# Summing the two products of the right factor on TensorE, in the first chunk's tables

## What was changed

Before, VectorE makes the two products R0 and R02 and adds them into R0. The new kernel leaves out the addition. W2 becomes four matmuls per group in place of two, one for each pair of a left and a right term, summed in PSUM. W3 is made by a new TensorE step: identity times R0 plus identity times R02, each 128x512 in fp32, in a PSUM bank of its own, from where ScalarE casts it (before, it cast R0 from SBUF). The new step follows each W2 step, so the ring of banks moves one further there. VectorE may overwrite R0 and R02 once TensorE has read them, where before it waited for the cast.

```diff
@@ the order of the steps ahead of block 0 (w3 after each w2) and in tables(g)
         if a < 8:
             T[1] += [("ml", a, 0), ("w1", a, 0)]
-            T[3] += [("w2", a, 0)]
+            T[3] += [("w2", a, 0), ("w3", a, 0)]
             T[4] += [("ml", a, 1), ("w1", a, 1), ("pf", a)]
-            T[6] += [("w2", a, 1)]
+            T[6] += [("w2", a, 1), ("w3", a, 1)]
             T[7] += [("tsa", a)]
...
@@ pe_w2, pe_w3
         w.wait_ge(*S["r0_made"].at((g, h)))
         self.free(w, before)
         for q in range(4):
-            out, right = m.banks[b][:, q * 128:(q + 1) * 128], m.R0[h][:, q].rearrange("p t c -> p (t c)")
-            e.matmul(out, lhsT=m.Lt[h][:, q].rearrange("p t c -> p (t c)"), rhs=right, start=True, stop=False)
-            ins = e.matmul(out, lhsT=m.Lt2[h][:, q].rearrange("p t c -> p (t c)"), rhs=right, start=False, stop=True)
+            out = m.banks[b][:, q * 128:(q + 1) * 128]
+            for i, (left, right) in enumerate(((m.Lt, m.R0), (m.Lt, m.R02), (m.Lt2, m.R0), (m.Lt2, m.R02))):
+                ins = e.matmul(out, lhsT=left[h][:, q].rearrange("p t c -> p (t c)"), rhs=right[h][:, q].rearrange("p t c -> p (t c)"), start=(i == 0), stop=(i == 3))
         ins.then_inc(*S["w2_made"].up((g, h)))
+
+    def pe_w3(self, e, w, g, h, b, before):
+
+        m, S = self.m, self.S
+        w.wait_ge(*S["r0_made"].at((g, h)))
+        self.free(w, before)
+        for i, right in enumerate((m.R0, m.R02)):
+            ins = e.matmul(m.banks[b][:, 0:512], lhsT=m.identf[:], rhs=right[h][:].rearrange("p g t c -> p (g t c)"), start=(i == 0), stop=(i == 1))
+        ins.then_inc(*S["w3_made"].up((g, h)))
 
     def pe_ut(self, e, w, g, b, before):
         m, S = self.m, self.S
...
@@ act_w3
             w.wait_ge(*S["ta_stored%d" % (g % 2)].at(g - 2))
         e.copy(out=self.table("W1", g, h).rearrange("p g k -> p (g k)"), in_=m.banks[b][:, 0:512]).then_inc(*S["w1_out"].up((g, h)))
 
-    def act_w2(self, e, w, g, h, b, before):
-        m, S = self.m, self.S
-        w.wait_ge(*S["r0_made"].at((g, h)))
+    def act_w3(self, e, w, g, h, b, before):
+        m, S = self.m, self.S
+        w.wait_ge(*S["w3_made"].at((g, h)))
         if g >= 3:
             w.wait_ge(*S["y_made"].at((g - 3, h)))
             w.wait_ge(*S["tw_stored%d" % (g % 3)].at(g - 3))
-        e.copy(out=self.table("W3", g, h), in_=m.R0[h][:].rearrange("p g t c -> p g (t c)")).then_inc(*S["w3_cast"].up((g, h)))
+        e.copy(out=self.table("W3", g, h), in_=m.banks[b][:, 0:512].rearrange("p (g k) -> p g k", g=4)).then_inc(*S["w3_cast"].up((g, h)))
 
     def act_gains(self, e, w):
         m, S = self.m, self.S
...
@@ dve_ml
         w.wait_ge(*S["c_out"].at(7))
         if g:
             w.wait_ge(*S["w2_made"].at((g - 1, h)))
-            w.wait_ge(*S["w3_cast"].at((g - 1, h)))
-            w.wait_ge(*S["r0_made"].at((g - 1, h)))
+            w.wait_ge(*S["w3_made"].at((g - 1, h)))
         R0, R02 = m.R0[h], m.R02[h]
         e.tensor_tensor(out=R0[:], in0=ins_b(m.BC[2][:, gs, :], 2, 8), in1=ins_b(m.c1R[:, gs, :], 3, 16), op=ALU.mult).then_inc(*S["r0_made"].up())
-        e.tensor_tensor(out=R02[:], in0=ins_b(m.BC[3][:, gs, :], 2, 8), in1=ins_b(m.c2R[:, gs, :], 3, 16), op=ALU.mult).then_inc(*S["r0_made"].up())
-        w.wait_ge(*S["r0_made"].last())
-        e.tensor_tensor(out=R0[:], in0=R0[:], in1=R02[:], op=ALU.add).then_inc(*S["r0_made"].up((g, h)))
+        e.tensor_tensor(out=R02[:], in0=ins_b(m.BC[3][:, gs, :], 2, 8), in1=ins_b(m.c2R[:, gs, :], 3, 16), op=ALU.mult).then_inc(*S["r0_made"].up((g, h)))
 
     def dve_w2(self, e, w, g, h, b, before):
         m, S = self.m, self.S
```

More of the change, by code:

```diff
@@ L56 @@
         SHARED[_n] = "sample_" + _engine
-for _engine, _names in (("pe", "a_turned bc_turned w1_made w2_made"), ("act", "act_setup a_copied c_out p_angle p_mag p_sin q_sin w1_out w3_cast"),
+for _engine, _names in (("pe", "a_turned bc_turned w1_made w2_made w3_made"), ("act", "act_setup a_copied c_out p_angle p_mag p_sin q_sin w1_out w3_cast"),
                         ("dve", "dve_setup b_out p_frac q_frac tq_made r0_made w2_out"), ("pool", "p_made lt_made")):
@@ L636, in plan @@
         P.extend([("arow", 0), ("arow", 1), ("xq", 0, 0)] + x0[:5] + [("mp", 0), ("mq", -1), ("mxe", -1), ("mxs", -1), ("pf", 0)] + x0[5:] + [("mp", 1), ("mq", 0)])
-        P.extend(x1[:6] + [("mxe", 0), ("mxs", 0), ("arow", 2), ("pf", 1), ("ml", 0, 0), ("w1", 0, 0), ("w2", 0, 0)] + x1[6:10] + [("mqf", 0), ("ml", 0, 1), ("w1", 0, 1), ("w2", 0, 1)])
-        P.extend(x1[10:] + [("cast",)] * 4 + [("ml", 1, 0), ("w1", 1, 0), ("w2", 1, 0), ("tsa", 0), ("tsq", 0), ("mp", 2), ("arow", 3), ("ml", 1, 1), ("w1", 1, 1), ("w2", 1, 1), ("tsa", 1)])
+        P.extend(x1[:6] + [("mxe", 0), ("mxs", 0), ("arow", 2), ("pf", 1), ("ml", 0, 0), ("w1", 0, 0), ("w2", 0, 0), ("w3", 0, 0)] + x1[6:10] + [("mqf", 0), ("ml", 0, 1), ("w1", 0, 1), ("w2", 0, 1), ("w3", 0, 1)])
+        P.extend(x1[10:] + [("cast",)] * 4 + [("ml", 1, 0), ("w1", 1, 0), ("w2", 1, 0), ("w3", 1, 0), ("tsa", 0), ("tsq", 0), ("mp", 2), ("arow", 3), ("ml", 1, 1), ("w1", 1, 1), ("w2", 1, 1), ("w3", 1, 1), ("tsa", 1)])
         for g in range(8):
@@ L828, in place @@
         light = {"ut": "ut_out", "x": "x_weighed", "scan": "h_part", "y": "y_summed", "tg": "tg_out", "zt": "zo_copied", "st": "state_out",
-                 "tx": "tx_out", "kt": "kt_out", "qt": "qt_out", "sc": "s_biased", "pv": "o_normed", "ot": "ot_out", "w1": "w1_out", "w2": "w2_out"}
+                 "tx": "tx_out", "kt": "kt_out", "qt": "qt_out", "sc": "s_biased", "pv": "o_normed", "ot": "ot_out", "w1": "w1_out", "w2": "w2_out", "w3": "w3_cast"}
         heavy = {"up": "relu", "down": "mlp_added", "glu": "glu_mult", "kvq": "kvq_normed", "o": "o_added"}
@@ L1070, in pe_prompt @@
     def pe_prompt(self, e, w):
-        do = {"w1": self.pe_w1, "w2": self.pe_w2, "ut": self.pe_ut, "x": self.pe_x, "scan": self.pe_scan, "y": self.pe_y, "tg": self.pe_tg, "zt": self.pe_zt, "st": self.pe_st,
+        do = {"w1": self.pe_w1, "w2": self.pe_w2, "w3": self.pe_w3, "ut": self.pe_ut, "x": self.pe_x, "scan": self.pe_scan, "y": self.pe_y, "tg": self.pe_tg, "zt": self.pe_zt, "st": self.pe_st,
               "tx": self.pe_tx, "kt": self.pe_kt, "qt": self.pe_qt, "sc": self.pe_sc, "pv": self.pe_pv, "ot": self.pe_ot,
@@ L1287, in act_prompt @@
     def act_prompt(self, e, w):
-        do = {"mp": self.act_mp, "mxe": self.act_mxe, "mxs": self.act_mxs, "w1": self.act_w1, "w2": self.act_w2, "gains": self.act_gains, "xq": self.act_xq, "xd": self.act_xd, "xn": self.act_xn, "ut": self.act_ut, "ge": self.act_ge, "tg": self.act_tg, "zt": self.act_zt, "st": self.act_st,
+        do = {"mp": self.act_mp, "mxe": self.act_mxe, "mxs": self.act_mxs, "w1": self.act_w1, "w3": self.act_w3, "gains": self.act_gains, "xq": self.act_xq, "xd": self.act_xd, "xn": self.act_xn, "ut": self.act_ut, "ge": self.act_ge, "tg": self.act_tg, "zt": self.act_zt, "st": self.act_st,
               "ss": self.act_ss, "rs": self.act_rs, "up": self.act_up, "glu": self.act_glu_step, "kvq": self.act_kvq, "kvn": self.act_kvn,
```

## What the kernel has to compute

```python
def s5_discretize(a_re, a_im, log_dt, b_re, b_im):
    dt = jnp.exp(log_dt.astype(F32))[:, None]
    mag = jnp.exp(dt * a_re)
    ab_re = mag * jnp.cos(dt * a_im)
    ab_im = mag * jnp.sin(dt * a_im)
    ...                                  # bb_re, bb_im: B scaled by (ab - 1) / a
    return ab_re, ab_im, bb_re, bb_im

# in s5_mixer
bu_re = jnp.einsum('blgc,gnc->blgn', uf, bb_re)      # and bu_im
_, _, xr, xi = lax.associative_scan(_ssm_combine, (a_seq_re, a_seq_im, bu_re, bu_im), axis=1)
y = (jnp.einsum('blgn,gcn->blgc', xr, c_re) - jnp.einsum('blgn,gcn->blgc', xi, c_im))
```

## Baseline

| What | Value |
|---|---|
| Median of 3 runs | 3750.64 us |
| Profiled execution, its own time | 3750.63 us |
| Its span on the slowest core | 3749.1 us |
| TensorE matmul busy | 2985.8 us, 80% |
| VectorE, ScalarE, GpSimd busy | 34%, 32%, 26% |
| First four fortieths of the span, TensorE busy in tenths | 1, 3, 5, 5 |
| First four fortieths, granted TensorE clock in tenths | 9, 6, 6, 6 |
| First four fortieths, DMA engines' busy share in tenths | 6, 9, 8, 8 |
| W1's first matmul (L1093), idle before it | 110.9 us, all for GpSimd's Lt |

### Its profile

The page is one execution under the profiler, slowest core; times in us unless marked ns, Lnnn a source line. Parts: engine busy times, 40 slices in busy tenths (PEclk is TensorE's granted clock), DMA queues, the critical chain, the costliest instruction groups (busy, mean ns, idle before and its releaser), DMA issues.

```text
span 3749.1 us, 51313 instructions; the slowest of 8 cores (3711.6 to 3749.1 us)
## 1 busy us (share of the span) xinstructions
PE 2985.8 (80%) x17148; PEld 1513.6 (40%) x17148; DVE 1293.2 (34%) x2578; ACT 1208.0 (32%) x2277; POOL 981.8 (26%) x1052
## 2 busy tenths in 40 slices
PE   1355479688878889999999999999999999944555
PEld 1344234344433444444444444444444444422242
DVE  3477224334332434211354444433343432011010
ACT  4254332241224122221535252525344342111110
POOL 1344143334333444241203030312112120311110
PEclk9666689899989999999999999999999999955656
DMA  6988977979798979565543454454545444543816
GB/s 131 152 143 131 220 197 201 251 227 238 204 249 226 233 204 244 151 191 180 171 134 124 135 168 142 155 177 127 169 133 169 129 147 135 169 101 101 245 51 194
DMA packets 535502, 641.70 MB, mean 171 GB/s; under 512 B 45488, under 2 KB 475696, under 8 KB 533616
## 3 DMA queue, kind: packets, MB, share of 16 engines
q1 hardware_dynamic: 533280, 595.43, 53.8%
q0 software_dynamic: 1968, 42.99, 8.6%
HBM read 624.95 MB, written 103.19 MB: 194 GB/s over the span
## 4 chain that ended last, share of the span: by engine, by line
PE 61%; DMA 14%; SPq 9%; ACT 5%; issue 4%; DVE 4%; POOL 2%; DVEq 0%; POOLq 0%; ACTq 0%
PE bank L1203 21%; PE bank L1193 18%; DMA xst<-xp 6%; PE bank L1224 4%; PE bank L1213 4%; PE bank L1234 3%; DMA W<-wup 2%; PE bank L1261 2%; SPq L959 2%; SPq L1011 2%; SPq L1004 1%; DMA Wu<-wup 1%; DMA W<-wdn 1%; DMA Wd<-wdn 1%; PE bank L1184 1%
## 5 line engine op out<-in xcount | busy, mean ns | idle before, releaser
L1193 PE MATMUL bank<-XT,W 128*128 128x512 bf16 x4096 | 969.2, 387 | 121.0 <-ACT Hh L1449 64.7
L1816 POOL TENSOR_TENSOR Hh<-Hh 128x512 bf16<-128x512 bf16 x512 | 534.1, 1045 | 1570.4 <-ACT Hh L1449 1565.9
L1203 PE MATMUL bank<-W,Hh 128*128 128x512 bf16 x4096 | 939.7, 379 | 4.4 <-DMA W<-wdn 4.0
L1193 PEld LDWEIGHTS bank<-XT,W 128*128 128x128 bf16 x4096 | 385.7, 99 | 572.2 <-issue 186.7
L1203 PEld LDWEIGHTS bank<-W,Hh 128*128 128x128 bf16 x4096 | 382.2, 98 | 437.9 <-issue 31.3
L1449 ACT ACTIVATE Hh<-bank 128x512 bf16<-128x512 f32 x512 | 304.5, 596 | 765.7 <-PE bank L1193 763.5
L1707 DVE TENSOR_TENSOR scf<-bank,bias 128x512 f32<-128x512 f32 x248 | 169.7, 688 | 337.9 <-PE bank L1261 282.2
L1213 PE MATMUL bank<-W,XTg 128*128 128x512 bf16 x1024 | 235.9, 394 | 51.9 <-DMA W<-wglu 25.4
L1504 ACT ACTIVATE exb<-scf 128x512 bf16<-128x512 f32 x248 | 154.9, 627 | 246.3 <-DVE scf L1707 147.8
L1794 POOL TENSOR_TENSOR Zb<-tA,tB 128x512 bf16<-128x512 f32 x64 | 82.1, 1283 | 362.9 <-DVE tB L1583 337.9
L1213 PEld LDWEIGHTS bank<-W,XTg 128*128 128x128 bf16 x1024 | 102.6, 101 | 183.3 <-issue 72.3
(11 more groups left out here) (331 smaller groups left out, 3415.0 us busy)
## 6 DMA issues: line engine op xcount, KB each, us to landing
W<-wup SPq DMA_DIRECT2D x128, 1024.0 KB, 7.0
W<-wdn SPq DMA_DIRECT2D x128, 1024.0 KB, 6.6
xst<-xp SPq DMA_DIRECT2D x65, 512.0 KB, 6.6
W<-wglu SPq DMA_DIRECT2D x64, 512.0 KB, 7.3
wup<-w_up POOLq DMA_DIRECT2D x16, 1024.0 KB, 13.8
wdn<-w_down POOLq DMA_DIRECT2D x16, 1024.0 KB, 14.7
R<-xp SPq DMA_DIRECT2D x8, 2048.0 KB, 13.8
sR<-R SPq DMA_DIRECT2D x8, 2048.0 KB, 12.6
```

The costliest lines, as they stand in the source:

```text
L1193: ins = e.matmul(m.banks[b][:, 0:512], lhsT=W[:, kt, (ft % 4) * 128:(ft % 4 + 1) * 128], rhs=m.XT[:, kt, :], start=(kt == 0), stop=(kt == 7))
L1203: ins = e.matmul(m.banks[b][:, 0:512], lhsT=m.Hh[:, ft, r * 128:(r + 1) * 128], rhs=W[:, f, :], start=(ft == 0), stop=(ft == 31))
L1816: e.tensor_tensor(out=m.Hh[:, ft, :], in0=m.Hh[:, ft, :], in1=m.Hh[:, ft, :], op=ALU.mult).then_inc(*S["squared"].up((l, u, ft)))
```

## Forecast, written ahead of the run

No engine was taken as full; engines hand work on in order in the first chunk. 26 us over six blocks plus about 4 for group 1, less 5 to 8 in the tail, gave 23 us: 3773 us, range 3755 to 3802.

## Timing with the edit

Slower: a run takes 0.8% more time than it did.

| | Before | Changed |
|---|---|---|
| Median of 17 runs each | 3759.64 us | 3797.15 us |
| Ratio, with its 95% interval | 1 | 1.008 [1.0055, 1.0105] |
| Profiled execution | 3750.63 us | 3777.13 us |
| Mean span of the eight cores in it | 3729.3 us | 3760.0 us |

The change made the kernel slower by 0.8%, about 30 us. The ratio leaves disturbed runs out on both sides, which the medians do not; it is the figure to go by, and puts the changed kernel at about 3781 us against the 3751 us of before.

A forecast was written before the change was run, and what follows sets the result against it.

The forecast's parts named there:

- The rival cause: Table building, first chunk: W3's further PSUM bank and ScalarE's cast waiting for TensorE cost the time; no chance given.
- VectorE's sum: First chunk's blocks: removing this 0.7 us instruction, twice a block, saves 0.7 us in the first half block.
- The addition: TensorE, each half block: added W2 and W3 matmuls take 7 us at the lower clock, about 3.5 at the higher.
- count in the first half: First half block: VectorE waits for W2, then follows x directly, so about 3.5 us less 0.7 saved gives 2.8 us.
- hidden in the second: Second half block: VectorE took W2 after x came, so about 1.9 of 3.5 us is hidden, leaving 1.6 us.
- the clock would rise in the longer run of matmuls: TensorE, first half block: the addition then costs about 3.5 us; if the clock stays low, time is near 3815 us.
- the tables made ahead of the blocks: Group 1, before the six blocks that build tables: about 4 us added.
- The tail: Part waiting on table stores and weight loads in DMA queues: may give back 5 to 8 us.
- the six blocks: First chunk's blocks that build tables: 4.4 us each, 26 us in all.
- The strongest way to the other side: Tail: later DMA waits absorb nearly the whole delay, VectorE and GpSimd gain from the missing sum: 3748 us, not slower.

## Looking back

### Why the prediction was right, and where its terms were off

The forecast was 3773 us, 0.6% over the 3751 us of before, with a range up to 3802 us. The measured ratio is 1.008 [1.0055, 1.0105], which is about 3781 us, and the median 3797 us.

The main cause is the one forecast. In the first chunk, where tables are built between steps of the scan, the added fp32 matmuls run on TensorE ahead of x, the step that multiplies the input with W1's table. VectorE, GpSimd, the next W1 and the scan all wait for x in turn, in a chain that no engine fills. The way from the start of W2 to x grew from 3.54 to 7.38 us in the first half of a block and from 2.13 to 5.67 us in the second, and the making of the tables took 294.7 us in place of 267.5 us. With W3's matmuls alone it was 10.1 us longer than before, with W2's added matmuls alone 10.7 us. A block took 35.8 us before and takes 39.7 us with the change, in the mean of the cores. With all of the change, but W3 moved behind x, it took 37.5 us, and with W2's added matmuls but no W3 on TensorE at all 37.4 us. With W2 and W3 both moved behind x the kernel took 3736 us, and the kernel before with its W2 moved in the same way took 3737 us. The rival cause, W3's way through PSUM and ScalarE's cast, cost nothing that shows: it is all there in the kernel whose blocks took 37.5 us.

- **VectorE's sum was said to save 0.7 us a block, in the first half only.** With the sum alone taken away the tables' stretch was 11.0 us shorter and the kernel 0.26% faster. The direct 0.7 us was about right (0.8 us between W1 and W2); the step that failed was to give the other sum, which runs when VectorE has time to spare, no value. It runs beside GpSimd's making of Lt, whose second instruction took 1.50 us with it and 1.04 us without. The saving is 1.2 us in a typical first half. The Trainium skill, "GPSIMD Engine Reference", section "Specifications", says that GpSimd shares its SBUF interfaces with VectorE and contends there with VectorE instructions that have two SBUF inputs; by that rule the sum is such an instruction, and these two durations agree.
- **The addition was said to be about 3.5 us in each half block.** It was 3.8 us in the first half and 3.5 us in the second, in the mean of all cores.
- **All of it was said to count in the first half, and 1.9 us to be hidden in the second.** The second half came out close: from x to the next W1 it took 1.6 us less than before, and the half block grew by 1.7 us where 1.6 us was forecast. The first half grew by 2.2 us where 2.8 us was forecast. There GpSimd's shorter Lt gave back 0.45 us, and another 0.4 us was hidden after all: VectorE weights W2 while W3 runs, where before this weighting stood between x and VectorE's work on x (which began 0.99 us after x's start before and 0.56 us now, in a block of one core). Together that made 4.4 us a block in the forecast and 3.8 us in the traces (21.0 us over 5.5 blocks).
- **That the clock would rise in the longer run of matmuls** was right on six cores: W3's matmuls took 1.88 us there in every block, and in a first half block of core 1 the granted clock went from 0.51 to 1.00 within W2. With either part of the addition alone the rise came later in the run or hardly (granted clock 0.58 and 0.55 from W2 to x, 0.79 with both). Over the kernel without the sum, either part alone made the stretch 21 to 22 us longer, and both together 38 us.
- **About 4 us for the tables made ahead of the blocks** was right: 4.3 us.
- **The tail was said to give back 5 to 8 us.** It gave back 2.7 us: from the last W2 to the gated unit it is 62.0 us before and 59.3 us after.
- **Two cores were not foreseen.** On cores 4 and 5 of the profiled execution the granted clock was 0.68 to 0.70 in the stretch of tables, against 0.75 to 0.77 on the other six, and the stretch was 302 to 303 us long against 290 to 296.
- **What stays open** is the part after the tables. The two profiled executions differ there by 6.4 us (3314.6 and 3321.0 us), though the instructions are the same. The two other kernels without added matmuls had 3317.3 and 3315.1 us, the four others with some of them 3317.7 to 3325.3 us. The kernels with added matmuls thus lie higher, but with one profiled execution each and a gap of 0.4 us it isn't shown that the change does it, nor by what way. The mean spans differ by 31 us: 27.2 us in the making of the tables, 2.7 us given back, and these 6.4 us.

That the total came close is in part luck, as errors of both signs met: the six blocks cost 23 us where 26 us was forecast, the tail gave back 2.7 us where 5 to 8 us was forecast, and the open 6.4 us were in no term.

The strongest way to the other side, that DMA waits would absorb the delay, did not happen in the order as it is. Something like it, the other way round, shows with W2 and W3 behind x: there two waits of ScalarE for stores of W1's table, of 18.9 and 18.1 us on one core, used up what the shorter blocks had gained over the kernel before in the same order.

### What to carry to other kernels

Where engines hand work to each other in a fixed order and none is full, ask of each instruction what stands behind it in its own queue. Moving work from a busy engine to an idler one can lose: here 16 us of VectorE's work, worth 11 us on the chain, became 61 us of TensorE's in front of the step that all others waited for. First look for a wait in which the new work fits, and place it there; and price an instruction that has time to spare by what it slows on the engine beside it.

### What the runs showed of the hardware

- More matmuls can cost less each. In the first half block either part of the addition left most of the run at the lower clock level (1.2 GHz), with a granted clock of 0.58 or 0.55: on core 1 W2's 32 records took 6.26 us, and W3's 4 took 3.00 us. With both, in the block shown, the same records took 5.17 us and 1.88 us; from 239.0 us to x the granted clock was 1.00, the upper level (2.4 GHz). W3's 1.88 us is the same in all blocks of six cores; W2's time varied, and was 6.75 us in a block of core 2.
- A fp32 matmul of 128 columns (two records) starts 0.43 us after the last at the lower level and 0.23 us at the upper, and one of 512 columns takes 0.86 us at the upper (1.72 us from W3's start to x's for two). The Trainium skill, "TensorE: Matmul & The Clock Gate", section "Wait — 56ns, not 53.3ns?", gives a start-to-start time of 106.7 ns for 128 columns in the cold state; the 0.43 us here are four times that.
- A third rate showed on two cores. On core 5 of the changed kernel each W3 took 2.28 us in place of 1.88 from 224 us on, on core 4 from 244 us on. One of them, in a run of matmuls without a pause since 256.75, and the granted clock of 0.81 around it (busy time by stretch, then the timeline of TensorE):

```profile
264.00:268.00 4.00, 4.00 (x24) 2.67 (x24) 1.61 (x2) 0.22 (x1) 0.00 (x0) 0.81 0.94 203
```

```profile
265.41 2.28 PE L1114 MATMUL bank<-R,identf 128*128 128x512 f32 x4
```

The Trainium skill, "TensorE: Matmul & The Clock Gate", section "Seeing it yourself", tells of a peak-current limiter that takes a whole die to 13/16 (81.2%) of the clock. The 0.81 agrees. That the whole die goes with it is not what this profile shows: on cores 6 and 7, on the die of cores 4 and 5, every W3 took 1.88 us. In the kernel with W3 but without W2's added matmuls, core 2 alone had W3s of 2.28 us.
